# First mixer reordered, its input loads moved, and the LayerNorm's reciprocal square root taken as exp of a logarithm

## What was changed

1. m0 has another order: in, u, conv, lna of half 0; in, conv, lna of half 1; out of half 0; u, pools, out of half 1. The weights' order follows. The pools of half 1 run by themselves between u and out.
2. The loads of the second half of the input (`load_x(3..5)`) and of the residual's tiles 0 to 2 are issued behind the u phase of half 0; those of tiles 3 and 4 beside out of half 0, tile 5 behind u of half 1.
3. Steps of the LNs are hung behind other units.
4. All LNs take `exp(-0.5 * ln(var + eps))` on ScalarE in place of `Sqrt` on ScalarE and `reciprocal` on VectorE.

```diff
     def plan_stage_groups():
-        for h in range(2):
-            a_order.extend(range(GA_M0IN, GA_M0IN + 6))
-        for h in range(2):
-            a_order.extend(range(GA_M0OUT, GA_M0OUT + 4))
+        a_order.extend(range(GA_M0IN, GA_M0IN + 6))
+        a_order.extend(range(GA_M0IN, GA_M0IN + 4))
+        a_order.extend(range(GA_M0OUT, GA_M0OUT + 4))
+        a_order.extend(range(GA_M0IN + 4, GA_M0IN + 6))
+        a_order.extend(range(GA_M0OUT, GA_M0OUT + 4))
...
         def p0b():
-            S.op("act", lambda e: e.activation(out=st_a, in_=st_a, func=AF.Sqrt, bias=dcol("eps"), scale=1.0),
+            S.op("act", lambda e: e.activation(out=st_a, in_=st_a, func=AF.Ln, bias=dcol("eps"), scale=1.0),
                  reads=[ka_, "DT"], writes=[ka_])
+            S.op("act", lambda e: e.activation(out=bm[:, 0:n], in_=st_a, func=AF.Exp, scale=-0.5),
+                 reads=[ka_], writes=[km])
         def p0c():
-            S.op("dve", lambda e: e.reciprocal(out=bm[:, 0:n], in_=st_a), reads=[ka_], writes=[km])
...
+    def load_x(i):
+        a, b = XP[i], XP[i + 1]
+        S.op("pool", lambda e: e.dma_start(out=hb[:, :, a:b], in_=xT[:, :, a:b], max_dma_last_dim=4096),
+             writes=[("hbx", i)], dma=("s_xb", i))
...
         # end of p_u
-            if h == 0:
-                load_hr(0, 1)
+            if h == 1:
+                load_hr(5, 1)
+            else:
+                for i in (3, 4, 5):
+                    load_x(i)
+                load_hr(0, 3)
...
         def p_conv():
             side = pool_list() if h == 0 else []
-            if h == 0:
-                load_hr(1, 2)
...
-            if h == 1:
-                load_hr(3, 3)
...
         # end of p_lna
-            ln_chain(items, base=5, per=7, split0=False, lead=2)
+            ln_chain(items, base=4, per=4, split0=False, lead=1, merge=2)
         def p_out():
             out_proj(h, lambda kc, sa, n: cat(h, kc, sa, n), GA_M0OUT, 0, final=(n_stages == 1),
-                     side=pools.pop() if h == 0 else [],
-                     **(dict(base=1, per=5, merge=3) if h == 0 else dict(stride=4)))
+                     side=[lambda: None] * 7 + [lambda: load_hr(3, 1), lambda: None, lambda: load_hr(4, 1)] if h == 0 else [],
+                     **(dict(base=6, per=7, merge=2, lead=1) if h == 0 else dict(base=8, lead=4, stride=4)))
         for p in ph:
-            {... "pool": lambda: pools.append(pool_list())}[p]()
+            {... "pool": lambda: [f() for f in pool_list()]}[p]()
...
     # end of stage_ffn; stage_m1's out_proj takes base=4, lead=2 too
-        ln_chain([main_ln_item(2 * l + 1, t, final) for t in tiles], stride=(4 if h == 0 else 1))
+        ln_chain([main_ln_item(2 * l + 1, t, final) for t in tiles], base=4, lead=2, stride=(4 if h == 0 else 1))
...
     load_x(0)
     a_prefetch(0)
     load_x(1)
     load_x(2)
     a_prefetch(2)
     S.op("pool", lambda e: e.dma_start(out=ident[:, :], in_=ctab_d[:, 0:128]), writes=["ident"], dma="s_id")
-    load_x(3)
     a_prefetch(3)
-    load_x(4)
-    load_x(5)
...
     stage_m0(0, ["in", "u", "conv", "lna"])
-    stage_m0(1, ["in", "conv", "lna", "u", "pool"])
+    stage_m0(1, ["in", "conv", "lna"])
     stage_m0(0, ["out"])
-    stage_m0(1, ["out"])
+    stage_m0(1, ["u", "pool", "out"])
```

More of the change, by code:

```diff
@@ L742, in build_mx @@
             b += n
-    pools = []
     def stage_m0(h, ph):
@@ L924, in p_lna @@
                                   xr=RB_KEYS, view=phase_view))
-            ln_chain(items, base=5, per=7, split0=False, lead=2)
+            ln_chain(items, base=4, per=4, split0=False, lead=1, merge=2)
         def p_out():
             out_proj(h, lambda kc, sa, n: cat(h, kc, sa, n), GA_M0OUT, 0, final=(n_stages == 1),
-                     side=pools.pop() if h == 0 else [],
-                     **(dict(base=1, per=5, merge=3) if h == 0 else dict(stride=4)))
+                     side=[lambda: None] * 7 + [lambda: load_hr(3, 1), lambda: None, lambda: load_hr(4, 1)] if h == 0 else [],
+                     **(dict(base=6, per=7, merge=2, lead=1) if h == 0 else dict(base=8, lead=4, stride=4)))
         for p in ph:
-            {"in": p_in, "u": p_u, "conv": p_conv, "lna": p_lna, "out": p_out, "pool": lambda: pools.append(pool_list())}[p]()
+            {"in": p_in, "u": p_u, "conv": p_conv, "lna": p_lna, "out": p_out, "pool": lambda: [f() for f in pool_list()]}[p]()
     def taps(buf, cb, n, w0, w2, kbuf, kcb):
@@ L1208, in stage_m1 @@
                  reads=[("cv", j, 2) for j in range(8)], writes=[("gsave", j) for j in range(8)])
-        out_proj(h, lambda kc, sa, n: ybuf[:, kc, sa:sa + n], GA_M1OUT, 2, final=(n_stages == 3), stride=(1 if h == 0 else 4))
+        out_proj(h, lambda kc, sa, n: ybuf[:, kc, sa:sa + n], GA_M1OUT, 2, final=(n_stages == 3), base=4, lead=2, stride=(1 if h == 0 else 4))
     S.op("sp", lambda e: e.dma_start(out=PT[:, :], in_=pt_d[:, :]), writes=["PT"], dma="s_pt")
@@ L1214, in build @@
     S.op("pool", lambda e: e.dma_start(out=mask[:, :], in_=ttab_d[:, NTAB:NTAB + 32]), writes=["mask"], dma="s_mk")
[L1216 to L1219, removed]
     load_x(0)
```

## The program it belongs to

```python
h = concat([meta, x])                          # (B, 16 + 2048, 1024)
# layer 0, mixer (m0)
a_val, a_gate, u = split(h @ w_in + b_in)      # 512 + 512 + 512
a = dwconv(a_val * sigmoid(a_gate), conv_w)    # width 31
a = silu(layer_norm(a, n_g, n_b))              # over 512 channels
p = multiscale_pool(u)                         # windows 2/4/8/16, mean minus token
p = einsum(p, pool_w) * pool_scale
h = layer_norm(alpha * h + concat([a, p]) @ w_out + b_out)
# ConvGLU (f0, f1)
g, v = split(h @ w_up + b_up)                  # 2816 + 2816
h = layer_norm(alpha * h + (silu(dwconv3(g)) * v) @ w_down + b_down)
# layer 1, mixer (m1)
bg, cg, v = split(h @ w_in + b_in)
h = layer_norm(alpha * h + (bg * dwconv3(cg * v)) @ w_out + b_out)
# layer_norm: (x - mean) * rsqrt(var + 1e-5) * g + b
```

## Where the time went without the edit

| | before |
|---|---|
| median of 3 runs (lowest, highest) | 1631.86 us (1631.86, 1633.4) |
| profiled execution, its time | 1631.11 us |
| span of its slowest core (core 7) | 1629.5 us |
| mean granted TensorE clock, core 7 | 0.957 |
| TensorE busy | 1456.4 us (89%) |
| VectorE busy | 998.9 us (61%) |
| ScalarE busy | 818.2 us (50%) |
| chain that ended last | PE 67%, DVE 14%, DMA 10%, ACT 5% |

### One profiled run, no edit

The page is one execution under the profiler, slowest core; times in us unless marked ns, Lnnn a source line. Parts: engine busy times, 40 slices in busy tenths (PEclk is TensorE's granted clock), DMA queues, the critical chain, the costliest instruction groups (busy, mean ns, idle before and its releaser), DMA issues.

```text
span 1629.5 us, 25884 instructions; the slowest of 8 cores (1615.1 to 1629.5 us)
## 1 busy us (share of the span) xinstructions
PE 1456.4 (89%) x9948; PEld 969.4 (59%) x9948; DVE 998.9 (61%) x1792; ACT 818.2 (50%) x1387; POOL 163.0 (10%) x309
## 2 busy tenths in 40 slices
PE   4798729749999999999998999899999999999996
PEld 2465516426666666666665565566666666666666
DVE  7104317687797227787227967784877523877647
ACT  1345627448787018776015423433787404676334
POOL 2100100001111001111000000000111101111100
PEclk9898869879999999999999999899999999999998
DMA  9786563244444353444453343343444543666512
GB/s 138 130 204 118 104 150 52 39 67 65 67 77 78 55 84 52 78 72 74 71 84 51 54 77 66 51 66 55 76 78 66 84 76 59 107 113 116 98 36 70
DMA packets 86663, 132.78 MB, mean 81 GB/s; under 512 B 5328, under 2 KB 46256, under 8 KB 86544
## 3 DMA queue, kind: packets, MB, share of 16 engines
q0 software_dynamic: 63808, 109.34, 41.8%
q1 hardware_dynamic: 22736, 21.80, 5.7%
HBM read 217.19 MB, written 14.79 MB: 142 GB/s over the span
## 4 chain that ended last, share of the span: by engine, by line
PE 67%; DVE 14%; DMA 10%; ACT 5%; issue 2%; SPq 2%; POOL 0%; ACTq 0%; DVEq 0%; POOLq 0%
PE ps L514 39%; PE ps L1035 14%; PE ps L521 5%; DMA cd<-arena 5%; PE ps L1113 3%; DMA xd<-arena 3%; PE ps L568 2%; DVE hr L604 2%; PE ps L570 2%; DVE ps L584 2%; DMA hb<-xT 2%; DVE hr L600 2%; DVE cb L936 1%; DVE hr L683 1%; DVE arena L1189 1%
## 5 line engine op out<-in xcount | busy, mean ns | idle before, releaser
L514 PE MATMUL ps<-hb,ringA 128*128 128x344 bf16 (+9 forms) x5952 | 891.8, 312 | 59.2 <-DMA ringA<-wA 28.6
L514 PEld LDWEIGHTS ps<-hb,ringA 128*128 128x128 bf16 x5952 | 585.3, 99 | 360.6 <-issue 67.7
L1035 PE MATMUL ps<-arena,ringB 128*128 128x344 bf16 (+3 forms) x1584 | 232.4, 309 | 0.0
L680 ACT ACTIVATE hb<-hr,PT 128x344 bf16<-128x344 f32 (+4 forms) x144 | 96.5, 670 | 252.1 <-DVE hr L604 251.1
L972 ACT ACTIVATE gb<-ps,PT 128x344 bf16<-128x344 f32 (+3 forms) x264 | 144.5, 547 | 123.7 <-PE ps L514 123.5
L1035 PEld LDWEIGHTS ps<-arena,ringB 128*128 128x128 bf16 x1584 | 153.3, 97 | 78.6
L474 POOL DMA_DIRECT2D ringA<-wA x140 | 98.5, 703 | 888.0 <-PE ps L514 752.1
L1042 DVE TENSOR_TENSOR hr<-ps,hr 128x344 f32<-128x344 f32 (+3 forms) x72 | 37.2, 516 | 176.4 <-PE ps L1035 176.4
L542 ACT ACTIVATE zz<-hr 128x344 bf16<-128x344 f32 (+8 forms) x152 | 65.6, 467 | 133.7 <-DVE hr L717 52.2
L936 DVE SCALAR_TENSOR_TENSOR cb<-gb,PT,cb 128x1031 f32<-128x1031 bf16 (+3 forms) x60 | 77.7, 1294 | 74.6 <-ACT cb L976 74.5
L568 PE MATMUL ps<-zz,ones 128*128 128x344 bf16 (+8 forms) x224 | 44.2, 346 | 87.7 <-ACT zz L542 42.4
(11 more groups left out here) (96 smaller groups left out, 1314.3 us busy)
## 6 DMA issues: line engine op xcount, KB each, us to landing
ringA<-wA POOLq DMA_DIRECT2D x140, 512.0 KB, 5.5
ringB<-wB POOLq DMA_DIRECT2D x27, 704.0 KB, 7.3
hr<-xT POOLq DMA_DIRECT2D x6, 1376.0 KB, 23.2
cd<-arena SPq DMA_DIRECT2D x32, 129.0 KB, 6.5
ringB<-cd SPq DMA_DIRECT2D x32, 129.0 KB, 5.9
outT<-hr SPq DMA_DIRECT2D x2, 1376.0 KB, 7.6
hb<-wB POOLq DMA_DIRECT2D x10, 256.0 KB, 7.8
xd<-arena SPq DMA_DIRECT2D x8, 266.0 KB, 6.4
```

The costliest lines, as they stand in the source:

```text
L514: inst = pe.matmul(bk[:, 0:b - a], wslot[:, kc, c0:c0 + 128], hb[:, kc, a:b], start=(kc == 0), stop=(kc == 7))
L680: S.op("act", lambda e: e.activation(out=hb[:, c, a:b], in_=hr[:, c, a:b], func=AF.Identity, bias=pcol(bname, li * 8 + c), scale=pcol(gnam ...
L1035: inst = pe.matmul(bk[:, 0:n], wslot[:, kc, :], hid[:, kc, a - lo:a - lo + n], start=(kc == 0), stop=(kc == NFC - 1))
```

## On the chip

Run time went down by 3.3%.

| | before | after |
|---|---|---|
| median | 1632.63 us (4 runs, from 1631.86) | 1578.44 us (4 runs, from 1575.32) |
| after : before | | 0.9672, 95% interval 0.9642 to 0.9703: 3.3% faster |
| profiled execution, its time | 1631.11 us | 1575.32 us |
| span of the slowest core | 1629.5 us (core 7) | 1573.7 us (core 6) |
| mean granted TensorE clock | 0.957 | 0.973 |

The changed kernel is 54.2 us faster by the medians, and its profiled span is 55.8 us shorter. Executions in which one die ran disturbed are left out of every ratio; of one experiment (the starts of the later LayerNorms) only two are left, so it has two times and no interval. The page's 40 slices of the kernel after (39.3 us each), TensorE's busy tenths and clock: the low ones, 5 and 6, are the fourth (118 to 157 us) and the sixth (197 to 236 us), and from the ninth to the last but one every digit is 9.

The account below looks back on a forecast made before the run. It took the kernel to be bound by TensorE after about 380 us, with idle holes before that in the first mixer. Savings of 23, 27, 6, 4 and perhaps 4 sum to 64 us, so 1568 us, range 1552 to 1596.

Parts of the forecast that it names:

- both holes: The two stretches of the first mixer where TensorE idles, 31.0 and 32.4 us; 23 and 27 us expected saved.
- low clock: First mixer: work that ran at the low TensorE clock in the two idle stretches comes back at full clock, 6 us.
- first loads: Kernel start: later input loads free the first weights from a full DMA queue, 4 us.
- reciprocal off VectorE: All LayerNorms: reciprocals of 2.24 us each leave VectorE, ScalarE gains an Exp; with later LayerNorm starts perhaps 4 us.
- softer starts: Changed LayerNorm starts in the parts after the first mixer; with the reciprocals' removal perhaps 4 us.
- first hole: First mixer, wait for the convolution's last results through DRAM: 31.0 us idle, 8 expected to stay, 23 saved.
- second hole: 300 to 380 us, LayerNorm of the first output projection before f0: 32.4 us idle, 5 to stay, 27 saved.
- u, pools and the second output projection: First mixer: some 60 us of matmuls (an estimate) laid over the LayerNorm of the first output projection.
- way to a slower kernel: Second input half lands late, crowding both halves' round trips, and Ln and Exp each load a table: 1640 us; slower 0.03.
- Mostly off the path: Claim that the reciprocals leaving VectorE, and ScalarE's added Exp, hardly touch the critical path; with the LayerNorm starts perhaps 4 us.
- fear of two table loads per LayerNorm: In all 31 LayerNorms Ln and Exp might each load a table (1.28 us a load); part of the 1640 us case.

## Review

### Why the prediction was right, and where its terms were not

The forecast was 1568 us (1552 to 1596) and faster with 0.95; 1578.44 us were measured, 54 us gained where 64 were forecast. Direction and range hold. That the sum comes so near is luck in the main, for two errors of size cancelled: the first mixer gave half of what was claimed, the LayerNorms' arithmetic and starts over six times as much.

| term | forecast | measured |
|---|---|---|
| first mixer: both holes, low clock, first loads | 23 + 27 + 6 + 4 = 60 us | 30.5 us (f0 begins at 335.8, not 366.3), some 10 of them by Ln and Exp |
| reciprocal off VectorE, softer starts | 4 us, over all parts | 25.3 us behind f0's start (22.9 in m1, 2.7 behind it, -0.3 in f0), and the 10 ahead of it |

**The main causes.** Three small parts of the change, and not the new order of the matmuls, carry nearly all of it. (1) The residual's tiles 3 to 5, 4.1 MB, no longer load while the convolution's results of half 1 go through DRAM. That alone, in the kernel before, took it from 1628.21 to 1612.72 us and let f0 (the layer's ConvGLU, right behind the mixer) begin 25.2 us sooner; put back alone in the changed kernel it cost 21 us (1599.13 us), and f0 began 21.9 us later. (2) Exp of a logarithm in place of Sqrt and reciprocal: alone it took the kernel before from 1630.55 to 1613.58 us; undone alone in the changed kernel it cost 28 us (1606.69 us). (3) The later starts of the LayerNorms of f0, m1 and f1: undone alone they cost some 16 us (1593.76 and 1595.8 us), nearly all in m1. Their prices as last parts (21, 28 and 16 us) sum to more than 54 us, since the parts help one another: in m1 the swap gave 6.3 us alone and 12.7 beside the new starts. How the later starts do it is shown only so far: VectorE's waits for the LayerNorms' statistics in m1 fell from some 18 us to 3.7.

**The new order** was not run by itself; what is left for it is an estimate. From the last convolution result to f0 it took 170.6 us before and 136.0 us after, 34.6 less. With only the three loads late it took 146.4 us, 24.2 less; the swap to Ln and Exp took 8.7 us off this stretch alone and 6.7 as the last part. That leaves 2 to 4 us for the order and the moved LayerNorm steps of the first mixer. They shifted the idle time more than they removed it: with only the loads late the first hole had 7.0 us idle and the second 32.1 us, in the changed kernel it is 15.6 and 16.7 us.

**The first hole: 31.0 us idle, 23 expected to go, 15.4 went** (15.6 us are idle in the 40 us from 200 to 240 after). The observation was right that DMA was full (share 0.97) and that a write on the chain took 18.97 us; after, such writes on the chain take 3.8 to 8.3 us. What was wrong is the credit: the prediction had the first output projection cover the wait for DRAM. It changed little, for four units of it stand ahead of the statistics where five units of the u projection stood before; in both kernels TensorE has nothing at all to do from 206 to 216 us. With the loads left in their old place, from the last convolution result to f0 it took 157.3 us with the new order (and the other parts of the change) and 161.9 us with the old order and Ln and Exp alone: 4.6 us, for the order and all else that differs there.

**The second hole: 32.4 us idle, 27 expected to go, 15.7 went.** From 250 to 310 us after, 16.7 us of TensorE are idle, at a granted clock of 0.83 to 0.90. Part of what went is the swap's. The step that failed is that "u, pools and the second output projection" would simply lie over the LayerNorm. The u projection and the pools hand their results to ScalarE first, and so does the LayerNorm: its squares (12.3 us from 240 to 300), its outputs (8.7 us), the u and pool evictions (5.8, 5.3 and 4.9 us). Groups by line of ScalarE, changed kernel, 240 to 300 us:

```profile
L548 ACT ACTIVATE zz<-hr,PT 128x344 bf16<-128x344 f32 x24 | 12.3, 586 | 0.0
L682 ACT ACTIVATE hb<-hr,PT 128x344 bf16<-128x344 f32 x13 | 8.7, 670 | 3.3 <-DVE hr L606 3.2
...
L812 ACT ACTIVATE arena<-ps,PT 128x344 bf16<-128x344 f32 x12 | 5.8, 558 | 0.0
L910 ACT ACTIVATE arena<-ps,PT 128x344 bf16<-128x344 f32 x10 | 5.3, 531 | 0.0
L885 ACT ACTIVATE pbuf<-ps 128x344 bf16<-128x344 f32 x11 | 4.9, 446 | 0.0
```

ScalarE is busy 16.7 and 16.3 of 20 us from 250 to 290 us. TensorE's waits at the pools are 10.2 us for it and 3.8 us for VectorE (waits, changed kernel, 220 to 380 us: engine line waited for, us in total, times, longest):

```profile
PE ps L908 <- ACT pbuf L885: 6.9, 4, 2.7
PE ps L908 <- DVE pbuf L903: 3.8, 2, 2.5
PE ps L908 <- ACT hb L682: 3.3, 2, 2.5
```

The work was on hand to cover VectorE's LayerNorm; it met the next engine. This is read from the waits; no run relieved ScalarE there.

**The low clock: 6 us expected before f0, none seen.** TensorE's busy time before f0 was 242.0 us before and 245.1 us after, for the same matmuls, and the granted clock fell anew in the new hole (0.67 from 120 to 140 us). The faster clock came in m1, which the prediction had left out: 8.3 us of busy time, with its waits gone.

**The first loads: 4 us expected, none shown.** They were to free the first weights, and did: the convolution of half 0 begins 13.2 us sooner (73.8 us; 87.0 with the loads put back). But its results go through DRAM beside 4.1 MB of residual and half the input, and a write of 129 KB then took 15.6 us in the median, 5.2 with the loads put back. That is the new hole: TensorE's idle time fell from 37.0 to 26.0 us in the first 100 us and rose from 8.3 to 25.8 us in the 60 behind them. With the loads put back the kernel took 1570.76 us, not distinguishable from the changed kernel by time, and f0 began 6.4 us sooner. The prediction's way to a slower kernel had named this mechanism (the second input half lands late and crowds out the round trips); it was real, at about 6 us by the marks, and the rest of the change outweighed it.

**Reciprocal and starts: 4 us expected, 25.3 behind f0's start and some 10 ahead of it** (f0 begins 9.1 us sooner with Ln and Exp alone in the kernel before, 10.9 us later with them undone in the changed one). The price was read rightly: 69.3 us of reciprocals leave VectorE, and its busy time fell from 998.9 to 930.3 us. "Mostly off the path" was the failed step. The prediction looked for gains only where TensorE's share was low, in the first mixer, and not at m1, where VectorE was busy 183.8 of 235 us and TensorE's waits summed to 22.6 us. Most of them were for evictions that stand in VectorE's queue with the reciprocals of 2.24 us. The fear of two table loads per LayerNorm had no ground: Ln and Exp together load 21 tables of 1283 ns in 31 LayerNorms, where Sqrt loaded 19. The Trainium skill (ScalarE: Activation LUTs, section "Table sets: the hidden batching unit") says that one set holds both functions and that ln then exp is one load. The trace agrees: no load stands before an Exp. The Trainium skill (ScalarE: Activation LUTs, section "What it computes") advises, in place of the function Rsqrt, VectorE's reciprocal followed by a Sqrt on ScalarE. The kernel before had these two, with the Sqrt first; where VectorE is the engine waited for, the measurement decides for Ln and Exp, by 17 us alone and 28 us as the last part.

### What to carry to other kernels

Before reordering matmuls to cover a wait for a DMA, look at what else is in the DMA queues during it: moving bulk loads of data needed much later behind the round trip took one edit, let the next stage start 25 us sooner and took 15.5 us off the median. But the place they move to must be free of such trips too: the early loads, moved beside another one, opened a new hole. Ask of every long elementwise instruction whether its engine is the one waited for in any stage, by the waits of that stage and not by the share over the span. When work is moved to cover a busy engine, count what its results cost on the other engines there.

### What the runs showed of the hardware

- A write of 129 KB on the chain took 18.97 us beside 4.1 MB of loads (DMA share 0.97) and 3.8 to 8.3 us without them, though the two kinds are issued on different queues (SyncE's and GpSimd's): here the small transfer paid for the bulk ones.
- A reciprocal of 128x344 f32 on VectorE took 2236 ns in the mean, the tensor_tensor that subtracts for the variance, of that shape, 505 ns; Exp of that shape on ScalarE took 452 ns.
- Ln and Exp share one activation table: 21 loads before Ln, none before Exp, in 31 pairs.
- The granted clock follows a hole of TensorE: 0.50 to 0.51, the level of 1.2 GHz, in the 20 us from 220 in the kernel before and in the run with the late loads put early, where TensorE was busy 4.0 and 0.2 us, behind 20 us in which it was busy 5.0 and 3.7; 0.96 and 1.00 in the same 20 us of the changed kernel and of the one with only these loads late.
